# Local-attention heads paired across row halves, and one stationary operand for the high and low parts of the low-rank columns

## The chip, the core and the metric

The kernel runs on one core of one Trainium2 chip. The metric is device time in microseconds, the median over runs of one execution. A core has a matrix engine (TensorE, PE in the rows, with its weight loads listed apart as PEld), a vector engine (VectorE, DVE), a scalar engine (ScalarE, ACT), GpSimd (POOL), and SyncE (SP), which here issues nearly all transfers. Each engine works through its own instructions in order and waits on semaphores that others raise.

## What is computed

Two layers run over 512 tokens of width 1024, all in float32. A layer projects the normalized tokens with one wide matrix, feeds four mixers from the columns of that projection, gates and merges their outputs, and then runs a mixture of 32 experts. Two pieces matter here:

```python
log_a = jax.nn.log_sigmoid((a_lr @ w_a2 + b_a)) / GLA_TAU     # a_lr: 16 columns of u @ W_in
# sliding-window attention: 4 query heads, 2 key/value heads, width 64, window 128
s = einsum('bkgnqd,bknsd->bkgnqs', qb, kb) * HD ** -0.5        # per block of 128 queries: 256 keys
p = exp(s - m); denom = sum(p) + exp(sink - m)
o = einsum('bkgnqs,bknsd->bkgnqd', p, vb) / denom
```

Query head h uses key/value head h // 2. The branch outputs (four heads of 64, so 256 wide) go through `w_branch[i]` to width 1024, are multiplied by a sigmoid gate and summed.

## The kernel before

**Split products.** Large products are kept near float32 accuracy by splitting each operand into a high part, rounded to the matrix engine's fast 4-byte type fp32r, and a low part, the rest. The function `mm3` (L554) issues three products for each: high by high (L556), high by low (L557) and low by high (L558). `uH` and `uL` hold the normalized tokens, turned so that the model width lies on the partitions. `raw`, `ringH` and `ringL` are a ring of four slots of weights: `raw` as loaded, `ringH` the high part (made by ACT in `split_h`, L1075), `ringL` the low part (made by POOL in `split_l`, L1345, in the same bytes as `raw`).

**The projection.** `UNITS` lists 12 units of up to 256 columns, `HALVES` cuts them into 23 halves that PE runs one after the other (`half`, L603). A half of kind "T" gives 128 columns for all 512 tokens: 8 blocks of the model width times three products of 512 tokens. Half 2 ("ga", unit 1) is the low-rank one: 128 columns are loaded and multiplied, of which the first 16 are used (`zaT`). After half 3 PE multiplies `zaT` by `wa2s` (`log_decay`, L634), which feeds the decays of the first mixer. Pieces of the mixers stand between the halves (`PIECES`, L755).

**The attention steps.** `step(s)` (L718, with a part of the same name on ACT and DVE) is a software pipeline over 32 items a layer, two at a time: 16 items of local attention, then 16 of the block attention ("moba"). `item(n)` (L65) says which head and block of 128 queries item n is. In one step PE multiplies the values of pair s-2 (L733), turns the probabilities of pair s-1 (L741) and makes the scores of pair s (L753); DVE masks the scores and finds the row maxima (L1629 to L1633), ACT takes the exponentials (L1156), DVE scales them (L1645). A score product contracts over the 64 elements of a head, so its operands take 64 of the 128 partitions: rows 0 to 63 or 64 to 127. For local attention the half is that of the key head, `h // 2`; for the block attention it is `h % 2`. The two items of a pair write two different banks. The last three halves of the projection carry steps 0 to 2, the first two branches (`branch`, L766) the others.

**Branches and experts.** A branch runs 8 times: 128 gate columns (24 products), one step, then the 256-wide branch product (6 products). `bfill` (L417) loads the branch's weights into `braw`, two buffers; `gate_fill` (L410) loads the gate columns. On SP the rounds of branches 1 and 2 are one hardware loop (L433). The output projection, the router and the experts follow; the experts' weights are streamed in, and most of their transfers are issued when PE or DVE has finished a named part.

What sets the order: every engine's program is written out by hand; there is no scheduler.

Of the kernel before, what the change touches and what calls it, by code (L numbers as in the profile page):

```python
# [21 lines left out]
RING = 4  # L22
# [8 lines left out]
N_CST = 9  # L31
# [33 lines left out]
def item(n):  # L65

    win, h, t = n < NITEMS // 2, n % 16 // 8 * 2 + n % 2, n % 8 // 2
    k0 = max(t - 1, 0) if win else 0
    return win, h, t, k0, t + 1 - k0


def trunk(nc, a, out):
# [50 lines left out]
    zaT = sb("zaT", [16, S], f32, R_T1 + 6 * KB)  # L123
# [54 lines left out]
    wa2 = small("wa2", [16, L, P])  # L178
    wa2s = small("wa2s", [16, P])
# [70 lines left out]
    branch_in = [signal(f"branch_in{x}", 16 * 8) for x in range(2)]  # L250
# [71 lines left out]

    block = ctx.enter_context(nc.Block())
# [35 lines left out]
    def _(sp):  # L359
# [7 lines left out]
        def constants():  # L367
            for dst, src in ((wa2[:], a["gla_w_a2"].rearrange("l r n -> r l n")),
                             (ba[:], a["gla_b_a"].rearrange("l n -> n l")),
# [9 lines left out]
        for lay in range(L):  # L379
# [30 lines left out]
            def gate_fill(g, u):  # L410
                slot = raw[:, u % RING, :].rearrange("p (k n) -> p k n", k=KD)

                hold(sp, bank_filled.h, bank_filled.at(lay, used_at(u - RING)) if isinstance(g, int) else bank_filled.at(lay, NH - 2 * (RING - 1)) + g * 2)
# [3 lines left out]
            def bfill(i, c):  # L417

                hold(sp, branch_filled.h, branch_filled.at(lay, 2 * c - 2) + i * 8)
                src = a["w_branch"][ds(lay, 1), ds(i, 1), :, c * 256:(c + 1) * 256].rearrange("o q (k p) n -> p (o q k) n", p=P)  # L420
                sp.dma_start(braw[c % 2][:].rearrange("p (k n) -> p k n", k=2), src).then_inc(branch_in[c % 2].h, 16)
# [11 lines left out]
            with sp.Fori(1, 3) as i:  # L433
# [117 lines left out]
    def _(pe):  # L551
# [19 lines left out]
        for lay in range(L):  # L571
# [31 lines left out]
            def half(q):  # L603
# [10 lines left out]
                if kind == "T":  # L614
# [103 lines left out]
            def step(s):  # L718
                if 2 <= s:
# [8 lines left out]
                    for i in range(item(n)[4]):  # L728
                        for n in pair_:
                            win, h, t, k0, nk = item(n)  # L730
                            o = ps[HD * (h % 2):HD * (h % 2 + 1), A[4] * 512 + t * P:A[4] * 512 + (t + 1) * P]
# [325 lines left out]
    def _(act):  # L1057
# [8 lines left out]
        for lay in range(L):  # L1066
# [8 lines left out]
            def split_h(u):  # L1075

                act.wait_ge(w_in_slot[u % RING].h, w_in_slot[u % RING].at(lay, 16 * (u // RING + 1)))
                n = 1024 if u == 1 else 2048
                fn(ringH[:, u % RING, 0:n], raw[:, u % RING, 0:n], ACT.Copy).then_inc(unit_high.h, 1)  # L1079
# [4 lines left out]
            def copy_out(q, dst, func=ACT.Copy):  # L1084
                bank_full(q)
                n = bank(q % 2) if dst.shape[0] == P else ps[0:16, (q % 2) * 512:(q % 2) * 512 + 512]
# [124 lines left out]
            def branch(i, steps):  # L1211
                for j in range(KD):
                    c, b = j // 2, (NH + j) % 2
                    if j % 2 == 0:
                        x = c % 2
                        act.wait_ge(branch_in[x].h, branch_in[x].at(lay, 16 * (c // 2 + 1)) + i * 32)
# [117 lines left out]
    def _(pool):  # L1334
# [8 lines left out]
        for lay in range(L):  # L1343

            def split_l(u):  # L1345
                n = 1024 if u == 1 else 2048
                s = u % RING
                hold(pool, unit_high.h, unit_high.at(lay, u + 1))
                gp_.tensor_tensor(ringL[:, s, 0:n], raw[:, s, 0:n], ringH[:, s, 0:n].bitcast(f32), ALU.subtract).then_inc(unit_low.h, 1)  # L1349
# [701 lines left out]
```

## Time and profile before

| | |
|---|---|
| median of 3 runs | 1491.13 us (1489.23 to 1492.7) |
| the profiled execution's own time | 1488.76 us |
| span of its trace | 1487.0 us |
| PE busy | 1401.3 us (94%) |
| DVE, ACT, POOL busy | 432.0, 474.9, 493.5 us |
| mean granted TensorE clock | 0.977 of 2.4 GHz |

The page gives busy time by engine, a view of the span in 40 slices, the transfers, the chain of work that ended last (followed back from the last instruction to what released each step) and the costliest groups of instructions. Queries of the trace give the same for a stretch, an engine or a tile. A matmul's listed duration holds its way through the array, so the durations of neighbours overlap; how long a piece of work holds the engine is read from the distance between starts, which is what the chain shows.

### The profile page before, as it was taken

What the parts mean: (1) busy time and instruction counts of PE and PEld (TensorE: products, weight loads), DVE (VectorE), ACT (ScalarE), POOL (GpSimd) and SP (SyncE); (2) the same over time, 40 slices, a digit from 0 to 9 for tenths busy, and PEclk for the clock granted to TensorE, in tenths of its full rate; (3) what the DMA queues carried; (4) which work ended last, traced back from release to release, by engine and by line L of the source; (5) the groups of instructions that cost most, each with busy time, mean ns of one, the idle gap of its engine ahead of it and who ended that gap; (6) DMA issues with size and microseconds to landing.
All of it is one profiled execution on the core that took longest, in us unless ns stands there. A gap on an engine that the chain in (4) does not pass through costs nothing.

```text
span 1487.0 us, 19004 instructions
## 1 busy us (share of the span) xinstructions
PE 1401.3 (94%) x7518; PEld 979.8 (66%) x7518; DVE 432.0 (29%) x1042; ACT 474.9 (32%) x818; POOL 493.5 (33%) x241
## 2 busy tenths in 40 slices
PE   5999999999999898988899999999999999988986
PEld 5888877788888633333388888777888875333333
DVE  3232544411122311111233335443112142121114
ACT  4522466632331111111244325666223311111112
POOL 3634433456660111111154342335566401111101
PEclk9999999999999799999999999999999998999999
DMA  6522222224375899999963223222243669999996
GB/s 239 197 86 70 87 71 72 71 72 162 106 258 206 334 409 420 419 420 416 389 233 109 78 64 101 77 72 71 71 163 129 238 237 410 415 421 419 420 414 260
DMA packets 128978, 331.22 MB, mean 223 GB/s; under 512 B 16469, under 2 KB 90245, under 8 KB 105336
## 3 DMA queue, kind: packets, MB, share of 16 engines
q1 hardware_dynamic: 120248, 314.28, 55.8%
q0 software_dynamic: 8640, 15.69, 2.8%
q8 instruction: 62, 1.02, 0.3%
q14 instruction: 28, 0.23, 0.0%
HBM read 312.16 MB, written 33.55 MB: 232 GB/s over the span
## 4 chain that ended last, share of the span: by engine, by line
PE 77%; DMA 17%; DVE 2%; ACT 1%; SPq 1%; issue 1%; POOL 1%; POOLq 0%; DVEq 0%; ACTq 0%
PE ps L556 18%; PE ps L557 17%; PE ps L558 17%; PE ps L939 13%; DMA w<-in_w 12%; DMA yb<-y_dram 2%; PE ps L753 2%; DMA x_dram<-hs 1%; PE ps L733 1%; PE ps L741 1%; PE ps L931 1%; DMA xg<-x_dram,toks 1%; PE ps L689 1%; SPq L455 1%; PE ps L850 1%
## 5 line engine op out<-in xcount | busy, mean ns | idle before, releaser
L556 PE MATMUL ps<-uH,ringH 128*128 128x512 f32 x720 | 282.0, 392 | 0.0
L557 PE MATMUL ps<-uL,ringH 128*128 128x512 f32 x720 | 280.5, 390 | 0.0
L558 PE MATMUL ps<-uH,ringL 128*128 128x512 f32 x720 | 280.3, 389 | 0.0
L939 PE MATMUL ps<-w,xT 128*64 128x512 f32 x1024 | 228.0, 597 | 16.0 <-DMA w<-in_w 13.5
L939 PEld LDWEIGHTS ps<-w,xT 128*64 128x64 f32 x1024 | 77.7, 138 | 161.4 <-issue 152.0
L1349 POOL TENSOR_TENSOR ringL<-raw,ringH 128x2048 fp32r<-128x2048 f32 (+1 forms) x31 | 137.9, 4458 | 82.9 <-ACT ringH L1079 82.9
L939 PE MATMUL ps<-w,hT 128*64 128x512 f32 x512 | 127.0, 642 | 31.3 <-DMA w<-in_w 19.5
L556 PEld LDWEIGHTS ps<-uH,ringH 128*128 128x128 f32 x720 | 135.2, 188 | 28.9 <-issue 0.7
L558 PEld LDWEIGHTS ps<-uH,ringL 128*128 128x128 f32 x720 | 135.2, 188 | 28.5
L557 PEld LDWEIGHTS ps<-uL,ringH 128*128 128x128 f32 x720 | 135.3, 188 | 27.6
L1395 POOL TENSOR_TENSOR ringL<-raw,ringH 128x2048 fp32r<-128x2048 f32 x32 | 146.9, 4592 | 5.4 <-ACT ringH L1220 5.4
L1426 POOL DMA_INDIRECT y_dram<-yy,toks x28 | 28.2, 1009 | 346.0 <-DVE yy L1883 324.9
L1294 ACT ACTIVATE silu<-ps,slot_w 128x256 f32<-128x256 f32 x32 | 15.2, 474 | 323.4 <-PE ps L939 323.3
L1398 POOL TENSOR_TENSOR merged<-merged,term 128x512 f32<-128x512 f32 x48 | 66.9, 1394 | 149.4 <-DVE term L1700 149.4
L1224 ACT ACTIVATE sig<-ps 128x512 f32<-128x512 f32 x64 | 38.3, 598 | 204.1 <-PE ps L558 204.0
L939 PEld LDWEIGHTS ps<-w,hT 128*64 128x64 f32 x512 | 38.0, 146 | 97.3 <-issue 79.3
L556 PE MATMUL ps<-ringH,uH 128*128 128x256 f32 x320 | 93.9, 294 | 3.5 <-POOL ringL L1349 2.5
L557 PE MATMUL ps<-ringL,uH 128*128 128x256 f32 x320 | 91.6, 286 | 0.0
L558 PE MATMUL ps<-ringH,uL 128*128 128x256 f32 x320 | 91.5, 286 | 0.0
L1700 DVE TENSOR_TENSOR term<-sig,ps 128x512 f32<-128x512 f32 x48 | 32.9, 686 | 198.3 <-PE ps L558 124.4
L1883 DVE SCALAR_TENSOR_TENSOR yy<-xg,first_choice,ps 128x512 f32<-128x512 f32 x56 | 39.4, 745 | 138.8 <-PE ps L939 138.8
L1839 DVE SCALAR_TENSOR_TENSOR hid<-silu,slot_w,ps 128x256 f32<-128x256 f32 x32 | 15.4, 481 | 211.5 <-ACT silu L1294 211.5
(260 smaller groups left out, 2074.0 us busy)
## 6 DMA issues: line engine op xcount, KB each, us to landing
w<-in_w SPq DMA_DIRECT2D x176, 1024.0 KB, 17.9
raw<-in_w_in SPq DMA_DIRECT2D x54, 1024.0 KB, 5.2
w<-in_w SPq DMA_DIRECT2D x32, 512.0 KB, 17.9
braw<-in_w_branch SPq DMA_DIRECT2D x32, 256.0 KB, 4.4
raw<-in_w_out SPq DMA_DIRECT2D x8, 1024.0 KB, 5.2
yb<-y_dram SPq DMA_DIRECT2D x8, 1024.0 KB, 16.0
h_dram<-hs SPq DMA_DIRECT2D x2, 2048.0 KB, 11.3
y_dram<-attT SPq DMA_DIRECT2D x8, 512.0 KB, 8.5
```

The source lines that it names most:

```text
L556: mm(o, h, rh, start=first, stop=False)
L557: mm(o, h, rl_, start=False, stop=False)
L558: return mm(o, l, rh, start=False, stop=last)
L753: mm(bank(A[n % 2], nk * P), q, k, start=True, stop=True).then_inc(scores_filled.h, 1)
L939: ins = mm(o[r], lhs[:, r], rhs[x], start=first, stop=last, skip_group_check=True)
L1224: fn(sig[:, j % 2, :], bank(b), ACT.Sigmoid).then_inc(bank_freed[b].h, 1)
L1349: gp_.tensor_tensor(ringL[:, s, 0:n], raw[:, s, 0:n], ringH[:, s, 0:n].bitcast(f32), ALU.subtract).then_inc(unit_low.h, 1)
L1395: gp_.tensor_tensor(ringL[:, s, :], raw[:, s, :], ringH[:, s, :].bitcast(f32), ALU.subtract).then_inc(unit_low.h, 1)
L1398: gp_.tensor_tensor(merged[:, j, :], merged[:, j, :], term[:, j % 2, :], ALU.add).then_inc(term_added.h, 1)
L1426: gp_.indirect_dma_start(y_dram, bass.IndirectOffsetOnAxis(toks[:, 1, p:p + 1], axis=0), yy[:], None, bounds_check=2 * S - 1, oob_is_err=F ...
L1700: v.tensor_tensor(term[:, j % 2, :], sig[:, j % 2, :], bank(A[5]), ALU.mult).then_inc(term_ready.h, 1)
L1883: last = v.scalar_tensor_tensor(yy[:, cc], xg[p % 3][:, cc], first_choice[:, p:p + 1], bank(A[c]), ALU.mult, ALU.add)
```

## The change

**Which heads form a pair.** `item(n)` gives a local-attention pair the heads h and h + 2 in place of h and h + 1. Heads h and h + 2 have different key heads, so one has its queries and keys in rows 0 to 63 and the other in rows 64 to 127. The order of the blocks, the number of items and all shapes stay. The outputs `o` now go to the column half `n % 2`, so `oH[2]` holds heads 0 and 2, `oH[3]` heads 1 and 3. The branch weights follow: for branch 1 `bfill` issues two transfers of 64 partitions in place of one of 128, the counts of `branch_in` grow, and SP's loop over branches 1 and 2 is written out.

**The low-rank half.** ACT rounds the 16 used columns of each block alone, POOL writes the low part beside it, so that slot 1 of `ringH` holds 8 blocks of 32 columns: 16 high, 16 low. PE multiplies each block by `uH` and by `uL`, 16 products with 32 output rows in place of 24 with 128. `zaT`, `wa2` and `wa2s` have 32 rows; `wa2` is loaded twice, so that the product after half 3 adds the two parts.

```diff
 def item(n):
-    win, h, t = n < NITEMS // 2, n % 16 // 8 * 2 + n % 2, n % 8 // 2
+    win, t = n < NITEMS // 2, n % 8 // 2
+    h = n % 2 * 2 + n % 16 // 8 if win else n % 16 // 8 * 2 + n % 2
...
+    def low_rank(ring, n, c):
+        return ring[:, 1, 0:KD * n].rearrange("p (k n) -> p k n", k=KD)[:, :, c:c + 16]
...
         def constants():
-            for dst, src in ((wa2[:], a["gla_w_a2"].rearrange("l r n -> r l n")),
-                             (ba[:], a["gla_b_a"].rearrange("l n -> n l")),
+            for g in range(2):
+                sp.dma_start(wa2[16 * g:16 * g + 16], a["gla_w_a2"].rearrange("l r n -> r l n"), allow_slow_non_contiguous=True).then_inc(s_cst.h, 16)
+            for dst, src in ((ba[:], a["gla_b_a"].rearrange("l n -> n l")),
...
             def bfill(i, c):
...
+                if i == 1:
+                    for g in range(2):
+                        r = slice(HD * g, HD * (g + 1))
+                        src = a["w_branch"][ds(lay, 1), 1, 2 * HD * g:2 * HD * (g + 1), c * 256:(c + 1) * 256].rearrange("o (k e) n -> e (o k) n", k=2)
+                        sp.dma_start(braw[c % 2][r].rearrange("p (k n) -> p k n", k=2), src).then_inc(branch_in[c % 2].h, 16)
+                    return
...
-            with sp.Fori(1, 3) as i:
+            for i in (1, 2):
...
-                if kind == "T":
+                if name == "ga":
+                    for k in range(KD):
+                        for y in (uH, uL):
+                            last = mm(ps[0:32, b * 512:(b + 1) * 512], ringH[:, s, 32 * k:32 * (k + 1)], y[:, k, :],
+                                      start=k == 0 and y is uH, stop=k == KD - 1 and y is uL)
+                elif kind == "T":
...
-                            o = ps[HD * (h % 2):HD * (h % 2 + 1), A[4] * 512 + t * P:A[4] * 512 + (t + 1) * P]
+                            o = ps[HD * (n % 2):HD * (n % 2 + 1), A[4] * 512 + t * P:A[4] * 512 + (t + 1) * P]
...
             def split_h(u):
...
-                n = 1024 if u == 1 else 2048
-                fn(ringH[:, u % RING, 0:n], raw[:, u % RING, 0:n], ACT.Copy).then_inc(unit_high.h, 1)
+                if u == 1:
+                    fn(low_rank(ringH, 32, 0), low_rank(raw, 128, 0), ACT.Copy).then_inc(unit_high.h, 1)
+                    return
+                fn(ringH[:, u % RING, :], raw[:, u % RING, :], ACT.Copy).then_inc(unit_high.h, 1)
...
             def split_l(u):
...
+                if u == 1:
+                    gp_.tensor_tensor(low_rank(ringH, 32, 16), low_rank(raw, 128, 0), low_rank(ringH, 32, 0).bitcast(f32), ALU.subtract).then_inc(unit_low.h, 1)
+                    return
```

On PE the program differs in the low-rank half alone. This is where it begins in layer 0, behind the last products of half 1 (256 columns); the names are the operands above, the shape is that of the result. Before:

```order
L557 MATMUL ps<-ringL_52,uH_49 128x256
L558 MATMUL ps<-ringH_53,uL_50 128x256
L556 MATMUL ps<-uH_49,ringH_53 128x512 [waits bank_freed0,unit_low]
L557 MATMUL ps<-uL_50,ringH_53 128x512
L558 MATMUL ps<-uH_49,ringL_52 128x512
L556 MATMUL ps<-uH_49,ringH_53 128x512
```

And now:

```order
L569 MATMUL ps<-ringL_52,uH_49 128x256
L570 MATMUL ps<-ringH_53,uL_50 128x256
L629 MATMUL ps<-uH_49,ringH_53 32x512 [waits bank_freed0,unit_low]
L629 MATMUL ps<-uL_50,ringH_53 32x512
L629 MATMUL ps<-uH_49,ringH_53 32x512
L629 MATMUL ps<-uL_50,ringH_53 32x512
```

The third product of each block is gone, and the result has 32 rows. The two waits are the same.

On POOL the split of unit 1 stands at the same place, in front of that of unit 2, which half 3 needs. Before:

```order
L1353 TENSOR_TENSOR rstd_148<-ms_147,cst_135 128x1 [waits mean_ready] x2
L1349 TENSOR_TENSOR ringL_52<-raw_51,ringH_53 128x1024 [waits unit_high]
L1349 TENSOR_TENSOR ringL_52<-raw_51,ringH_53 128x2048 [waits s_cst,unit_high]
L1381 MEMSET attT_90 128x2048
L1349 TENSOR_TENSOR ringL_52<-raw_51,ringH_53 128x2048 [waits unit_high] x2
```

And now:

```order
L1374 TENSOR_TENSOR rstd_148<-ms_147,cst_135 128x1 [waits mean_ready] x2
L1368 TENSOR_TENSOR ringH_53<-raw_51,ringH_53 128x8x16 [waits unit_high]
L1370 TENSOR_TENSOR ringL_52<-raw_51,ringH_53 128x2048 [waits s_cst,unit_high]
L1402 MEMSET attT_90 128x2048
L1370 TENSOR_TENSOR ringL_52<-raw_51,ringH_53 128x2048 [waits unit_high] x2
```

The split of unit 1 shrinks from 1024 elements on each partition to 128; nothing moves past it.

On SP this is the start of branch 1's rounds, each a gate load (`raw`) and a branch-weight load (`braw`). Before, with the loop's register work (ISA, REGISTER_ALU):

```order
L433 ISA
L415 ISA [waits bank_filled]
L415 DMA raw_51<-in_w_in 128x8x256
L338 ISA
L421 ISA [waits branch_filled]
L421 DMA braw0_99<-in_w_branch 128x2x256
```

And now:

```order
L421 DMA raw_51<-in_w_in 128x8x256 [waits bank_filled]
L430 DMA braw0_99<-in_w_branch 64x2x256 [waits branch_filled]
L430 DMA braw0_99<-in_w_branch 64x2x256
L421 DMA raw_51<-in_w_in 128x8x256 [waits bank_filled]
L430 DMA braw1_100<-in_w_branch 64x2x256 [waits branch_filled]
L430 DMA braw1_100<-in_w_branch 64x2x256
```

The order of the loads and the waits in front of them are the same; a branch-weight load of branch 1 is two issues.

## Rows read from the trace of the kernel before

**Rows 1.** The page, chain that ended last: shares of the span by engine
```profile
PE 77%; DMA 17%; DVE 2%; ACT 1%; SPq 1%; issue 1%; POOL 1%; POOLq 0%; DVEq 0%; ACTq 0%
```
**Rows 2.** Waits of PE, whole span: total us, times, longest
```profile
PE ps L556 <- POOL ringL L1349: 2.5, 1, 2.5
PE ps L556 <- DVE uL L1491: 1.0, 1, 1.0
```
**Rows 3.** Timeline of PE: low-rank half's first row, next half's first; both layers
```profile
36.09 0.40 PE L556 MATMUL ps<-uH,ringH 128*128 128x512 f32 x1
...
41.56 0.28 PE L556 MATMUL ps<-ringH,uH 128*128 128x256 f32 x1
...
766.49 0.40 PE L556 MATMUL ps<-uH,ringH 128*128 128x512 f32 x1
...
771.96 0.28 PE L556 MATMUL ps<-ringH,uH 128*128 128x256 f32 x1
```
**Rows 4.** Chain in order of time, score pairs: start us, us, what
```profile
163.28 0.64 PE ps L753 x4
...
170.09 1.06 PE ps L753 x4
...
231.50 0.42 PE ps L753 x4
...
239.91 0.63 PE ps L753 x4
...
257.79 1.06 PE ps L753 x4
```
**Rows 5.** Line L753, local attention: counts, duration ns min/median/max, first and last start, shapes
```profile
L753 PE MATMUL ps<-swk,swq x64: 272/376/480, 163.2 to 953.3; 64*128 64x256 f32 x48, 64*128 64x128 f32 x16
```
**Rows 6.** The chain again: a 256-column product mid-half, and one behind scores
```profile
42.31 0.12 PE ps L558
...
171.14 0.32 PE ps L556
```
**Rows 7.** Timeline of POOL and ACT: weight splits before half 3, both layers
```profile
33.54 4.62 POOL L1349 TENSOR_TENSOR ringL<-raw,ringH 128x2048 fp32r<-128x2048 f32 x1 [7.21 <-ACT ringH L1079]
...
763.26 6.97 POOL L1349 TENSOR_TENSOR ringL<-raw,ringH 128x1024 fp32r<-128x1024 f32 x2 [4.65 <-ACT ringH L1079]
...
762.04 2.85 ACT L1079 ACTIVATE ringH<-raw 128x1024 fp32r<-128x1024 f32 x2
```
**Rows 8.** SP's issues, landing of units 2 and 3, ACT's split of unit 2
```profile
6.22 2.00 SPq L375 DMA_DIRECT2D wa<-in_gla_w_a  x1
...
16.41 1.02 SPq L388 DMA_DIRECT2D raw<-in_w_in  x2
...
DMA to landing us min/median/max: 9.7/10.8/11.9
...
31.46 1.91 ACT L1079 ACTIVATE ringH<-raw 128x2048 fp32r<-128x2048 f32 x1
```
**Rows 9.** Timeline: step 0's last scaled probabilities, step 1's first turns
```profile
168.63 0.29 DVE L1645 TENSOR_SCALAR pr<-pr,rden 128x128 f32<-128x128 f32 x1
...
169.70 0.38 PE L741 MATMUL ps<-cst,pr 128*128 128x128 f32 x2
```
**Rows 10.** Line L421, branch-weight loads: issue to landing
```profile
DMA to landing us min/median/max: 2.6/4.4/6.8
```
**Rows 11.** Stretches (PE, PEld, DVE, ACT, POOL, granted clock, DMA), and one PE row
```profile
74.00:111.00 37.00, 37.00 (x316) 31.22 (x315) 13.92 (x26) 8.53 (x12) 12.76 (x4) 1.00 0.27 84
...
490.00:500.00 10.00, 8.27 (x37) 7.93 (x37) 5.27 (x30) 1.31 (x3) 0.03 (x1) 0.50 1.00 346
...
490.06 1.90 PE L850 MATMUL ps<-wr,hTt 128*128 128x40 f32 x8
```
**Rows 12.** Waits of SP's queue, 395 to 520 us, and the chain at 488 us
```profile
SPq L338 <- PE ps L558: 62.6, 6, 19.6
...
488.44 10.52 DMA x_dram<-hs
```

More of the change, by code:

```diff
@@ L30 @@
 NH = len(HALVES)
-N_CST = 9
+N_CST = 10
 NITEMS = 2 * HEADS * NT
@@ L122, in trunk @@
     vv = sb("vv", [P, NT, 256], f32, R_T1 + 10 * KB)
-    zaT = sb("zaT", [16, S], f32, R_T1 + 6 * KB)
+    zaT = sb("zaT", [32, S], f32, R_T1 + 6 * KB)
     sr = sb("sr", [P, NT, 256], f32, R_T1 + 14 * KB)
@@ L177, in trunk @@
     cdec, nhalf = cst[:, 512:513], cst[:, 520:536]
-    wa2 = small("wa2", [16, L, P])
-    wa2s = small("wa2s", [16, P])
+    wa2 = small("wa2", [32, L, P])
+    wa2s = small("wa2s", [32, P])
     ba = small("ba", [P, L])
@@ L249, in trunk @@
     unit_low = signal("unit_low", U_ALL)
-    branch_in = [signal(f"branch_in{x}", 16 * 8) for x in range(2)]
+    branch_in = [signal(f"branch_in{x}", 16 * 10) for x in range(2)]
     branch_high = signal("branch_high", 16)
@@ L411, in gate_fill @@
                 slot = raw[:, u % RING, :].rearrange("p (k n) -> p k n", k=KD)
-                hold(sp, bank_filled.h, bank_filled.at(lay, used_at(u - RING)) if isinstance(g, int) else bank_filled.at(lay, NH - 2 * (RING - 1)) + g * 2)
+                hold(sp, bank_filled.h, bank_filled.at(lay, used_at(u - RING) if g < 6 or g >= 14 else NH - 2 * (RING - 1) + g * 2))
                 src = a["w_in"][ds(lay, 1), :, ds(g * 256 + COL["gate"], 256)].rearrange("o (k p) n -> p (o k) n", p=P)
@@ L1085, in copy_out @@
                 bank_full(q)
-                n = bank(q % 2) if dst.shape[0] == P else ps[0:16, (q % 2) * 512:(q % 2) * 512 + 512]
+                n = bank(q % 2) if dst.shape[0] == P else ps[0:32, (q % 2) * 512:(q % 2) * 512 + 512]
                 fn(dst, n, func).then_inc(bank_freed[q % 2].h, 1)
@@ L1215, in branch @@
                         x = c % 2
-                        act.wait_ge(branch_in[x].h, branch_in[x].at(lay, 16 * (c // 2 + 1)) + i * 32)
+                        act.wait_ge(branch_in[x].h, branch_in[x].at(lay, 32 * i + (32 if i > 1 else 0) + (32 if i == 1 else 16) * (c // 2 + 1)))
                         fn(bH[x][:], braw[x][:], ACT.Copy).then_inc(branch_high.h, 1)
@@ L1345, in split_l @@
             def split_l(u):
-                n = 1024 if u == 1 else 2048
                 s = u % RING
                 hold(pool, unit_high.h, unit_high.at(lay, u + 1))
-                gp_.tensor_tensor(ringL[:, s, 0:n], raw[:, s, 0:n], ringH[:, s, 0:n].bitcast(f32), ALU.subtract).then_inc(unit_low.h, 1)
+                if u == 1:
+                    gp_.tensor_tensor(low_rank(ringH, 32, 16), low_rank(raw, 128, 0), low_rank(ringH, 32, 0).bitcast(f32), ALU.subtract).then_inc(unit_low.h, 1)
+                    return
+                gp_.tensor_tensor(ringL[:, s, :], raw[:, s, :], ringH[:, s, :].bitcast(f32), ALU.subtract).then_inc(unit_low.h, 1)
             def norm_scale(n):
```

## Prediction

> **What bounds the kernel now.** I read the chain of waits first. PE holds 77% of it, transfers 17%, the other engines a per cent or two each [rows 1]. The next question is where in the program PE waits, since time taken from PE counts only where PE is the one that is late. The list of PE's waits has two rows on the lines of the projection, and both lie at the front of a layer: 2.5 us once for the first low part of the weights, 1.0 us once for the last low part of the tokens [rows 2]. No wait of PE stands between half 2 of the projection and the end of the branches, in either layer. There the chain is PE from piece to piece, so a PE piece that gets shorter brings forward everything behind it, until another engine is late. Two pieces are at stake, the low-rank half and the score pairs of local attention.
>
> **The low-rank half.** Its first product starts at 36.09 us and the next half's at 41.56, in layer 1 at 766.49 and 771.96 [rows 3]: 5.47 us for 24 products, 0.228 each. All products stream 512 tokens, before and after, and I take their time to go by that and not by the number of stationary columns. So 16 products take 16 x 0.228 = 3.65 us, and 1.82 us goes from each layer. What the trace does not show is an fp32r product with 32 stationary columns following another one on the same columns. What bounds it from both sides: the best case is the same distance, 1.82 us gained. The nearest cost is the change of form at the half's two ends: a first 256-column product behind the scores holds PE 0.32 us, one within a half 0.12 [rows 6], so 0.20 us for one change, and 0 to 0.4 us for the two that are new here. I take 0.2, the middle, since those 0.20 us are also a change between number formats, which does not occur here. That leaves 1.62 us a layer. A far bound: if every weight load lay open behind its product, 16 loads of at most the 0.2 us of that row would make it a loss of 1.4 us a layer (16 x 0.2 - 1.82).
>
> The Trainium skill says, on its page TensorEngine Tiling (Array Packing), under Tiling Modes, Key Properties, that changing the tiling mode drains the engine, and 32 output columns are another mode than 128; this speaks against this half of the change. The trace agrees in kind: its 0.20 us behind the scores [rows 6] is such a boundary. By the rule with that row's full price the sum below would end 0.4 us higher, without the rule 0.4 us lower.
>
> **What lies beside it.** The log-decay product keeps its 512 tokens; 32 in place of 16 contracted rows stay within one pass. Half 3 comes 1.82 us earlier and needs the low part of unit 2. In layer 0 POOL ends that at 33.54 + 4.62 = 38.16 us, PE would ask at 41.56 - 1.82 = 39.74: 1.6 us to spare. In layer 1 POOL's two splits end at 763.26 + 6.97 = 770.23, and PE would ask at 770.14 [rows 3, 7]. That would be 0.1 us late if POOL's share stayed; but the first of the two splits falls from 1024 elements to 128, and ACT's pair, 2.85 us, loses most of 2.85 - 1.91 = 0.94 [rows 7, 8]. ACT then ends near 764.1, POOL 4.62 later near 768.7, 1.4 us ahead. I cost this edit at nothing; without that cover it costs 0.1 us.
>
> The second load of `wa2` is one more issue on SP, ahead of the loads of units 2 and 3 and the store of `hs`; the first one holds SP 2.00 us. Those loads are issued from 16.41 us and land 9.7 to 11.9 us after their issues, so by 16.41 + 1.02 + 11.9 = 29.3 us at the latest; ACT turns to unit 2 at 31.46, after work for the token tiles [rows 8]. Between 0 and 2.0 us later there is still no wait, since 2.1 us of slack is left on ACT and 1.6 more on POOL. Nothing.
>
> **The scores.** Local attention's pairs hold PE 0.64 us with 128 keys and 1.06 us with 256. The block attention issues the same operation with the same operand shapes, but with its two heads in opposite row halves, and there a pair holds PE 0.42 us with 128 keys and 0.63 with 256; its 512-key pair takes 1.06, what local attention takes for 256 [rows 4]. This is the measurement of the change in the kernel itself: doubling the keys costs 0.42 us where the pair shares a row half and 0.21 where it does not, so products in opposite halves run side by side. Since `item` pairs heads h and h + 2 now, which have different key heads, I take the block attention's times: 1.06 - 0.63 = 0.43 us for each 256-key pair and 0.64 - 0.42 = 0.22 for each 128-key pair. The rows count 48 products with 256 keys and 16 with 128 [rows 5], four rows to a pair, over two layers: 12 and 4 pairs. Gain 12 x 0.43 + 4 x 0.22 = 6.04 us, 3.02 a layer. From the other side, if nothing runs side by side the gain is 0; a loss has no source, as the operations are the same.
>
> A step's softmax chain may then be late. Its tightest place is step 0: the last probabilities are scaled at 168.63 + 0.29 = 168.92 us and PE turns the first pair at 169.70 [rows 9], 0.78 us later. This pair has 128 keys, so PE comes 0.22 us earlier, and 0.56 us remain. In the other steps PE comes 0.43 us earlier, and DVE starts at most 0.1 us later, since both scores of a pair now end together. I cost that at nothing; if step 0's slack were used up everywhere, the gain would shrink by the shortfall and by no more, since a wait can only give back what was gained.
>
> The branch weights: branch 1's load is two issues of half the size. A load lands 2.6 to 6.8 us after its issue [rows 10]; its buffer was freed two rounds of two gate halves earlier, and one gate half alone is 24 products, 5.5 us at the distance above, so more than 10 us lie between. The time of the second issue, and what SP saves on the loop, are nothing against that.
>
> **Sum.** Each layer loses 1.62 + 3.02 = 4.64 us, the kernel 9.28. Does all of it reach the end? Behind the branches the chain goes over the router's transfers (10.52 us from 488.44) to the expert weights. SP issues these when PE has finished a named part, and its waits there are for PE's output projection, 62.6 us of them [rows 12]; so the stream starts earlier by as much as PE does, and layer 1 begins earlier by the same. Against the profiled execution's own 1488.76 us this gives 1479.5. That execution lies 2.4 us under the median of the three runs, 1491.13, and I carry the difference over: 1491.13 - 9.28 = 1481.9 us.
>
> **The rivals.**
> - *The scores do not overlap* (the change does not do what it says). For: nothing but that the trace has no local pair of this kind. Against: the block attention's rows with the same shapes. Left is the low-rank half: 2 x 1.62 = 3.2 us, 1487.9.
> - *The low-rank products pay more*: their weight loads lie open, each up to 0.2 us, and the half loses up to 1.4 us a layer. For: no row of this form. Against: products with other stationary shapes keep one distance throughout [rows 3]. Gain 6.04 - 2.8 to 6.04, so 1485 to 1487.9.
> - *The gain is given back*: softmax, POOL or the expert stream is late by part of it, about half of 9.3 us; 1486.5. For: the expert stage is fed by transfers, and its waits shift with every run. Against: the slacks above.
> - *Slower*: TensorE's clock falls in the low-rank half, which now uses a quarter of the columns. From 490 to 500 us, with 37 small products, the granted clock is 0.50, the 1.2 GHz level, and 8 products of 40 columns take 1.90 us [rows 11]; behind it the time doubles. Priced here: the half's 3.65 us and half 3's 5.84 (41.56 to the decay product, 48 products of 0.12 each plus ends) would double, 9.5 us a layer, 19.0 in all; less 9.3 gained it ends at 1500.8. It decides from the point where a layer loses 4.64 us, that is the half itself and 1.0 us of the next. Against: from 74 to 111 us, where the first mixer's many small products stand among the halves, the clock is 1.00, the 2.4 GHz level [rows 11]. Beside it, the Trainium skill's page TensorE: Matmul & The Clock Gate (What's actually happening) has the clock follow how busy the engine has been, which leaves open whether narrow products count less; no row here shows that alone.
>
> **How the numbers follow.** A measurement of this kernel can tell about 0.2%, 3.0 us, from no change. Forecast, both parts pay (1480 to 1485): 0.78. Scores without overlap 0.06, half of it beyond 3.0 us. Dear low-rank products 0.05. Gain given back in part 0.05, of which 0.01 leaves less than 3.0 us. Clock 0.04. The last 0.02 is no change for a reason not seen. Faster by over 0.2%: 0.78 + 0.03 + 0.05 + 0.04 = 0.90; within 0.2%: 0.03 + 0.01 + 0.02 = 0.06; slower: 0.04. The range starts where nothing is lost to the change of form (1491.13 - 9.7 = 1481.4) and the runs come out as far below their median as before (1.9 us, with a little more for the transfers): 1479.0. Its upper end takes in the dear products and the partial gains, 1487.5; the case without overlap and the clock stay out.
>
> **What would show it.** In the profile of the changed kernel: local score pairs of 0.63 and 0.42 us in the chain; 3.6 to 4.1 us from the first low-rank product to the next half in both layers; no new wait of PE on low parts of weights, on probabilities or on branch weights; the router's first transfer about 4.6 us earlier; a granted clock of 1.00 around the low-rank half. It is wrong if score pairs keep their times, if PE waits in the steps, or if the expert stage ends as late as before.

## The result, and the profile after

The changed kernel takes 1481.1 us (median of 5 runs, 1479.74 to 1485.16), the kernel before 1491.13 (5 runs, 1489.23 to 1494.33): 10.0 us less by the medians. The ratio over the runs is 0.9942 with a 95% interval of 0.993 to 0.9953, that is 8.6 us, between 7.0 and 10.4. The forecast was 9.28 us less and 1481.9. The profiled execution of after takes 1481.1 us with a span of 1479.3, against 1488.76 and 1487.0: 7.7 us between the two.

The chain of after has the shares of before to within 1% [rows 1], and PE the same two waits at the front of a layer [rows 2]. From the page and from the list of PE's waits (total us, times, longest):

```profile
PE 77%; DMA 16%; DVE 2%; SPq 1%; ACT 1%; issue 1%; POOL 1%; POOLq 0%; DVEq 0%; ACTq 0%
```

```profile
PE ps L568 <- POOL ringL L1370: 2.5, 1, 2.5
PE ps L568 <- DVE uL L1512: 1.0, 1, 1.0
```

So on the lines of the projection no wait came in the place of the work that went; the list has none on the score and turn lines either. The three products of `mm3` are now the lines L568 to L570, the low-rank products L629, the scores L770, their turns L758.

The timeline of PE at the two ends of the low-rank half, layer 0 and then layer 1 (start, us, engine, line, operation); it answers to [rows 3]:

```profile
34.34 0.28 PE L570 MATMUL ps<-ringH,uL 128*128 128x256 f32 x1
34.46 0.39 PE L629 MATMUL ps<-uH,ringH 128*32 128x512 f32 x1
34.69 0.39 PE L629 MATMUL ps<-uL,ringH 128*32 128x512 f32 x1
...
37.94 0.40 PE L629 MATMUL ps<-uL,ringH 128*32 128x512 f32 x1
38.17 0.28 PE L568 MATMUL ps<-ringH,uH 128*128 128x256 f32 x1
...
762.74 0.39 PE L629 MATMUL ps<-uH,ringH 128*32 128x512 f32 x1
...
766.45 0.28 PE L568 MATMUL ps<-ringH,uH 128*128 128x256 f32 x1
```

From the first low-rank product to the next half it is 3.71 us in both layers, 0.232 for each of 16 products; before it was 5.47. That is 1.76 us a layer. The first product starts 0.12 us after the last one of half 1, and the next half 0.23 behind the last, each the usual distance behind a product of that size: neither end shows a price.

The chain in order of time, score pairs of local attention (start, us, what), against [rows 4]:

```profile
163.06 0.42 PE ps L770 x4
169.63 0.63 PE ps L770 x4
177.16 0.63 PE ps L770 x4
```

The pairs have the block attention's times. The stretch of the steps, from the first output turn ahead of step 0 to the start of the last value products, was 148.99 us before (148.98 in layer 1) and is 145.88 in both layers now: 3.11 us a layer. Its ends in PE's timeline of layer 0, before and then after:

```profile
162.24 1.03 PE L707 MATMUL ps<-cst,on 128*128 128x128 f32 x8
...
311.23 1.09 PE L733 MATMUL ps<-prT,mv 128*64 128x128 f32 x16
```

```profile
162.02 1.03 PE L724 MATMUL ps<-cst,on 128*128 128x128 f32 x8
...
307.90 1.09 PE L750 MATMUL ps<-prT,mv 128*64 128x128 f32 x16
```

The two edits together are thus 2 x (1.76 + 3.11) = 9.74 us.

Why do the two profiled executions differ by 7.7 only? Followed along PE's starts, after stands against before at -1.63 us when the low-rank half begins (34.46 against 36.09), at -3.4 behind it, at -0.2 at step 0, at -3.3 behind the steps, at -3.75 when layer 1's low-rank half begins (762.74 against 766.49), at -5.5 behind that, at -8.6 behind layer 1's steps, and at -7.7 at the end. Four pieces are not the edits': the front of layer 0 (-1.6), the two expert stages (-0.4 and +0.9), and 3.2 us lost ahead of step 0. The windows of 2 us there show the last (window, us, busy time of PE, PEld, DVE, ACT, POOL, granted clock, DMA share, GB/s):

```profile
142.00:144.00 2.00, 2.00 (x26) 1.56 (x24) 0.69 (x1) 0.00 (x0) 0.00 (x0) 1.00 0.22 47
144.00:146.00 2.00, 2.00 (x27) 1.80 (x23) 0.00 (x0) 0.00 (x0) 0.00 (x0) 0.90 1.02 328
146.00:148.00 2.00, 2.00 (x15) 1.78 (x14) 0.00 (x0) 0.00 (x0) 0.00 (x0) 0.50 0.45 157
148.00:150.00 2.00, 2.00 (x13) 1.98 (x10) 0.83 (x2) 1.15 (x3) 0.00 (x0) 0.50 0.00 0
150.00:152.00 2.00, 2.00 (x5) 1.54 (x6) 1.02 (x4) 1.98 (x2) 0.75 (x1) 0.50 0.00 0
152.00:154.00 2.00, 2.00 (x9) 1.61 (x8) 0.00 (x0) 0.21 (x1) 2.00 (x1) 0.90 0.00 0
```

From about 146 to 152 us the granted clock is 0.50, the 1.2 GHz level, though PE is busy throughout. PE's timeline tells what it did before:

```profile
141.99 0.39 PE L570 MATMUL ps<-uH,ringL 128*128 128x512 f32 x1
142.31 0.45 PE L704 MATMUL ps<-prev,bT 32*128 32x64 f32 x8
142.69 1.10 PE L706 MATMUL ps<-vv,attT 128*128 128x64 f32 x8
143.73 0.45 PE L704 MATMUL ps<-prev,bT 32*128 32x64 f32 x8
144.11 1.10 PE L706 MATMUL ps<-vv,attT 128*128 128x64 f32 x8
145.14 0.45 PE L704 MATMUL ps<-prev,bT 32*128 32x64 f32 x8
145.52 1.93 PE L706 MATMUL ps<-vv,attT 128*128 128x64 f32 x8
```

This is the mix-out of the retention, four bursts of 16 rows each, two rows to a small product, behind half 18; in the third burst the 8 rows of L706 take 1.93 us in place of 1.10. In the profile of before the clock is 1.00 through the same bursts, which start at 145.69 us there:

```profile
148.00:150.00 2.00, 2.00 (x26) 1.80 (x25) 0.00 (x0) 0.00 (x0) 0.00 (x0) 1.00 1.06 368
150.00:152.00 2.00, 2.00 (x20) 1.81 (x20) 0.80 (x3) 1.22 (x5) 0.00 (x0) 1.00 0.14 47
```

Whether the change causes that is one of the questions below.

### The profile page after: what moved, and what is told of

Same layout as the page of the kernel before. It is cut to its first block, busy times and chain, and to the rows that moved or that the text cites. A ratio compares the mean times of both kernels' runs of the same rounds, so it can differ in the third digit from the quotient of the medians.

```text
span 1479.3 us, 18875 instructions
## 1 busy us (share of the span) xinstructions
PE 1395.6 (94%) x7502; PEld 969.5 (66%) x7502; DVE 430.4 (29%) x1042; ACT 473.6 (32%) x818; POOL 489.8 (33%) x241
## 4 chain that ended last, share of the span: by engine, by line
PE 77%; DMA 16%; DVE 2%; SPq 1%; ACT 1%; issue 1%; POOL 1%; POOLq 0%; DVEq 0%; ACTq 0%
PE ps L568 18%; PE ps L569 17%; PE ps L570 17%; PE ps L956 13%; DMA w<-in_w 12%; DMA yb<-y_dram 2%; PE ps L770 1%; PE ps L750 1%; PE ps L758 1%; PE ps L706 1%; PE ps L948 1%; SPq L467 1%; PE ps L867 1%; DMA x_dram<-hs 1%; DMA hs<-in_x 1%
## 5 line engine op out<-in xcount | busy, mean ns | idle before, releaser
L568 PE MATMUL ps<-uH,ringH 128*128 128x512 f32 x704 | 276.1, 392 | 0.0
L569 PE MATMUL ps<-uL,ringH 128*128 128x512 f32 x704 | 274.6, 390 | 0.0
L570 PE MATMUL ps<-uH,ringL 128*128 128x512 f32 x704 | 274.5, 390 | 0.0
L1370 POOL TENSOR_TENSOR ringL<-raw,ringH 128x2048 fp32r<-128x2048 f32 x29 | 133.3, 4606 | 81.8 <-ACT ringH L1098 81.8
L568 PEld LDWEIGHTS ps<-uH,ringH 128*128 128x128 f32 x704 | 132.6, 188 | 28.6 <-issue 0.7
L570 PEld LDWEIGHTS ps<-uH,ringL 128*128 128x128 f32 x704 | 132.4, 188 | 27.9
L1416 POOL TENSOR_TENSOR ringL<-raw,ringH 128x2048 fp32r<-128x2048 f32 x32 | 147.1, 4597 | 5.4 <-ACT ringH L1239 5.4
L568 PE MATMUL ps<-ringH,uH 128*128 128x256 f32 x320 | 93.4, 292 | 3.5 <-POOL ringL L1370 2.5
L570 PE MATMUL ps<-ringH,uL 128*128 128x256 f32 x320 | 91.0, 284 | 0.0
```

The source lines that it names most:

```text
L568: mm(o, h, rh, start=first, stop=False)
L569: mm(o, h, rl_, start=False, stop=False)
L570: return mm(o, l, rh, start=False, stop=last)
L1370: gp_.tensor_tensor(ringL[:, s, :], raw[:, s, :], ringH[:, s, :].bitcast(f32), ALU.subtract).then_inc(unit_low.h, 1)
L1416: gp_.tensor_tensor(ringL[:, s, :], raw[:, s, :], ringH[:, s, :].bitcast(f32), ALU.subtract).then_inc(unit_low.h, 1)
```

## The experiments

My theory: both parts pay as summed, because PE is the chain there and nothing else is late. The rivals in question: the gain does not come from the row halves; the 32-column form has a price of its own; part of the gain is given back, now by the clock.

**The pairing alone.** The changed kernel with the low-rank part as before:

```diff
-                if name == "ga":
...
-                elif kind == "T":
+                if kind == "T":
...
-                if u == 1:
-                    fn(low_rank(ringH, 32, 0), low_rank(raw, 128, 0), ACT.Copy).then_inc(unit_high.h, 1)
...
+                n = 1024 if u == 1 else 2048
+                fn(ringH[:, u % RING, 0:n], raw[:, u % RING, 0:n], ACT.Copy).then_inc(unit_high.h, 1)
...
```

> The pairing of the heads alone; the low-rank columns go as in the kernel before, high and low weights as separate products of 16 columns. My theory: the two edits are separate stretches of TensorE's chain, so this one is worth what the score pairs save, 2 x 3.0 to 3.1 us: 6.0 to 6.2 us less than before, about 1485.0, with first products of a pair 0.42 us apart and second ones 0.63. Rival (the pairs do not lie side by side, or the probabilities arrive later than the shorter products ask): within 1 us of before. Rival (the two gains help each other, as by the time at which the weights of a later unit are ready): less than 5 us or more than 7 us.

Measured: 1485.35 us (8 runs) against 1491.75 (25 runs), 6.4 less, ratio 0.9955 (0.9938 to 0.9972). In its trace the stretch of the steps is 145.88 us in both layers, as in the full change, and the low-rank half 5.47, as before. The pairing is worth 2 x 3.11 = 6.22 us; in layer 0 no stretch between the low-rank half and the steps changed by more than 0.04 us.

**The low-rank half alone.** The changed kernel with `item` and the branch weights of before:

```diff
-    win, t = n < NITEMS // 2, n % 8 // 2
-    h = n % 2 * 2 + n % 16 // 8 if win else n % 16 // 8 * 2 + n % 2
+    win, h, t = n < NITEMS // 2, n % 16 // 8 * 2 + n % 2, n % 8 // 2
...
-                if i == 1:
-                    for g in range(2):
...
```

> The low-rank columns' high and low parts in one stationary operand alone; the heads keep their order and the sliding-window and retention scores go one after the other in pairs as before. My theory: 24 products of the low-rank half become 16 at about 0.23 us, 2 x 1.6 to 1.8 us: 3.2 to 3.6 us less than before, about 1487.7. Rival (a change of form of the stationary operand costs at each entry and exit of the half): 2 us less or none. Together with the pairing alone it should add up to what the full change saves, 9.3 to 10 us; a sum that falls short or goes beyond by over 1 us would say that the two are not separate.

Measured: 1488.34 us (12 runs), 3.4 less than the same runs of before, ratio 0.9979 (0.9969 to 0.9989). Its trace has 3.71 us for the half in both layers and 148.99 for the steps. The two parts add to 9.8 us, and the sum of their traced stretches is 9.74, as in the full change.

**Sixteen products of 128 columns.** The kernel before, with the low part of the low-rank weights left out:

```diff
-                if kind == "T":
+                if name == "ga":
+                    for k in range(KD):
+                        for y in (uH, uL):
+                            last = mm(bank(b), wH[:, k, off:off + P], y[:, k, :], start=k == 0 and y is uH,
+                                      stop=k == KD - 1 and y is uL)
+                elif kind == "T":
```

> The kernel before with only the high part of the low-rank weights: the low part is left out, and the half is 16 products with a stationary operand of 128 columns. It has as many products and moving columns as the low-rank edit alone, but never leaves the form of the products around it. If a product costs by its 512 moving columns, the two agree within 0.5 us: 3.2 to 3.7 us less than before. If the 32-column form costs something at its entry and exit, this one is faster than the low-rank edit alone by that, 0.4 to 0.8 us over both layers by the allowance that the sum made (0.2 us for each layer).

Measured: 1489.21 us (12 runs), 2.5 less, ratio 0.9982 (0.9971 to 0.9993). That is below the 3.2 to 3.7 expected, with an interval (1.0 to 4.3 us) that takes them in; the two halves in its trace are 3.45 us shorter together (1.81 and 1.64). The totals of this kernel and of the low-rank edit can't be told apart; the timeline can. PE's timeline of its half, layer 0 and then layer 1:

```profile
34.94 0.40 PE L617 MATMUL ps<-uH,ringH 128*128 128x512 f32 x1
...
38.60 0.28 PE L556 MATMUL ps<-ringH,uH 128*128 128x256 f32 x1
...
768.34 0.40 PE L617 MATMUL ps<-uH,ringH 128*128 128x512 f32 x1
...
771.76 0.39 PE L617 MATMUL ps<-uL,ringH 128*128 128x512 f32 x1
772.17 0.38 PE L556 MATMUL ps<-ringH,uH 128*128 128x256 f32 x1
```

Layer 0: 3.66 us, 0.229 a product. The form with 32 columns takes 3.71, so it costs 0.05 us a half and not the 0.2 I had set aside. Layer 1 shows something I had only argued: the last product starts at 771.76, the next half could follow 0.23 later, at 771.99, and starts at 772.17. Here POOL still splits 1024 elements of unit 1, and its timeline has

```profile
765.12 7.00 POOL L1354 TENSOR_TENSOR ringL<-raw,ringH 128x1024 fp32r<-128x1024 f32 x2 [4.65 <-ACT ringH L1084]
```

which ends at 772.12. Half 3 is 0.18 us late, where the prediction said 0.1 for a shorter half without POOL's smaller split. In the low-rank edit the first split is 128 elements, and POOL in layer 1 reads

```profile
760.57 4.64 POOL L1370 TENSOR_TENSOR ringL<-raw,ringH 128x2048 fp32r<-128x2048 f32 x1 [1.35 <-ACT ringH L1098]
```

in the changed kernel: it ends at 765.21, 1.24 us ahead of PE's 766.45.

**The pairing undone in the block attention.** The changed kernel, in which the block attention's pairs are put into one row half:

```diff
-    h = n % 2 * 2 + n % 16 // 8 if win else n % 16 // 8 * 2 + n % 2
+    h = n % 2 * 2 + n % 16 // 8
...
-                if i == 1:
+                if i in (1, 2):
...
```

> The changed kernel with the pairing of the block attention undone: its pairs become heads h and h + 2, which have their queries and keys in the same row half, and the branch weights of that branch follow in two halves as those of local attention do. Heads, shapes, counts and results stay. My theory (only whether a pair lies in opposite row halves sets its time): the pairs with 128, 256, 384 and 512 keys go from 0.42, 0.63, 0.85 and 1.06 us to 0.64, 1.06, 1.49 and 1.91 (the first two as local attention had them before the change, then 0.43 more for each further 128 keys, worked out). That is 2.14 us for four pairs, 4.3 a layer, 8.6 us in all: 1.2 us less than before, about 8.5 us above the changed kernel. Rival (the gain came from the new order of the heads or of the operands' reads, not from the row halves): the block pairs keep their times and the kernel stays about 9 us faster than before. Rival (behind longer pairs the softmax chain has more cover and gives some back): less than 7 us of loss.

Measured: 1490.63 us (12 runs) against 1491.05 (17 runs), ratio 0.9995 (0.9984 to 1.0006), that is 0.4 us less than before by the medians, between 2.4 less and 0.9 more by the interval. The chain of its layer 0:

```profile
217.00 0.63 PE ps L770 x4
225.84 0.64 PE ps L770 x4
234.46 1.06 PE ps L770 x4
243.50 1.49 PE ps L770 x4
253.43 1.91 PE ps L770 x4
```

The first row is the last local pair, still in opposite halves. The four block pairs are at 0.64, 1.06, 1.49 and 1.91, each as expected to the hundredth. The steps stretch to 150.09 us, 4.21 more than in the changed kernel (4.28 expected), so the softmax chain gave nothing back. Heads, shapes and counts are the same. The pairs now hold heads h and h + 2, the order that made the local pairs faster, and here, where it puts a pair into one row half, they are slower: this settles that the row halves make the gain and not the order of the heads, and it prices them over four sizes. Shared keys are ruled out too: in the kernel before, the two heads of a local pair read the same keys, but in the block attention every head has keys of its own, and its pairs in one row half take the same times.

**The full change again, and the clock in the mix-out.** The changed kernel once more, beside the two parts:

> The full change once more, on the same chip as its two parts. My theory: 9.7 us less than before (2 x 1.76 for the low-rank half, 2 x 3.11 for the score pairs), between 9 and 10.5. Beside it the profile is to be read for the clock granted in the retention's mix-out of layer 0: it was 0.50 from 146 to 152 us in the first profile of this kernel and 1.00 in that of before. If the drop belongs to the change, it is there again and in the parts alone that move this stretch (low-rank alone by 3.4 us, pairing alone by none); if it is chance, it is missing in some.

Measured: 1484.37 us (6 runs), 7.4 less, ratio 0.995 (0.9931 to 0.9968): 2.3 short of the traced 9.74 and below the 9 to 10.5 expected, with an interval of 4.8 to 10.3. The parts measured beside it add to 9.8, 2.4 more than this, where over 1 us was to mean that the two are not separate. The totals are too coarse to decide that; what shows that they are separate is the trace, which has the same 3.71 and 145.88. The mean clocks of its runs are 0.970 to 0.973; of before's 25 runs, 0.970 to 0.977. In its profile the mix-out of layer 0 has the drop again (0.50 from 150 to 152 us), which costs 1.6 us against the profile of before. More is lost elsewhere: its two expert stages, from the last value products to the next layer's low-rank half and to the last product, are 2.4 and 1.8 us longer than in the first profile of before (457.61 against 455.26 us, 436.76 against 435.01). So I took both kernels again.

> The kernel before once more, for its clock in the retention's mix-outs and around them (146 to 154 us, and near 880 us in layer 1). If the drop to 0.50 there comes and goes by chance, it can be there in this kernel too; if it belongs to one of the two edits, it is never there. One profile without it decides nothing.

> The kernel before a third time, for the same place and the same question as the second one.

> The changed kernel once more, for the same place: the granted clock was 0.50 from about 146 to 152 us in its two profiles so far, and in one of the two kernels with one edit alone near 880 us. If the drop is a matter of chance, it is missing in some profile of this kernel.

Measured: before 1489.89 and 1490.95 us, the changed kernel 1485.26, one run each. Without any edit the expert stages of before come out up to 1.5 and 1.7 us longer in these two profiles than in its first (456.77 and 436.68 us), so the record does not put the longer ones above on the change. The granted clock in the mix-outs of layers 0 and 1 is 1.00 in both profiles of before; in that of the changed kernel it falls to 0.50 in both layers. By then the drop looked like a part of the change. Against it stood the kernels with one part: the low-rank half alone had none, the pairing alone one in layer 1, and the sixteen products of 128 columns, which contain neither edit's form, two.

The last set tried a remedy and took the changed kernel a fourth time. The mix-out's four bursts are put between the wide products of half 18:

```diff
                         last = mm3(bank(b), wH[:, k, off:off + P], wL[:, k, off:off + P], uH[:, k, :], uL[:, k, :],
                                    k == 0, k == KD - 1)
+                        if q == 18 and k in (1, 3, 5):
+                            mix_out(1, [k // 2])
...
-                      18: lambda: mix_out(1), 20: lambda: out_transposes(1)}
+                      18: lambda: mix_out(1, [NT - 1]), 20: lambda: out_transposes(1)}
```

> The changed kernel with the retention's mix-out spread out: its four bursts (8 products with 32 rows and 8 of 64 columns each, 1.38 us) no longer stand in a row behind half 18 of the projection, but one behind each fourth of that half, between its 512-column products. Same products, same waits. In three profiles of the changed kernel the granted clock fell to 0.50 in or behind four of six mix-outs, for 1.7 to 3.4 us lost each, 3.4 us a run on the mean; in three profiles of before it fell in none of six. My theory (the clock falls because PE does 5.5 us of narrow products in a row, and the moment at which they come decides whether): between wide products it stays at 1.00, the drops go, and 3.4 us less the price of six more changes of form in the kernel for each layer (0.08 to 0.09 us each by the rows around the mix-out: 0.5 a layer, 1.0 in all) leaves about 2.4 us less than the changed kernel on the same chip. Rival (the drop has nothing to do with the bursts standing in a row): drops stay and it is 1 us slower.

> The spread kernel once more, for a second profile of the clock from 136 to 156 us and from 864 to 886: 1.00 by my theory, a drop in at least one of the two layers by the rival.

> The changed kernel on the same chip as the spread one, and a fourth profile of it for the clock in the mix-outs. Between 7 and 10 us less than before; a drop in the mix-out of at least one layer.

> The kernel before with the same spreading of the mix-out. If spreading helps by the clock alone, it has nothing to help here (no drop in six mix-outs of three profiles) and costs its changes of form: about 1 us slower than before, 1492. If it makes the kernel before faster by 2 us too, the gain of the spread change is not, or not alone, the drops that were seen.

Measured, with 17 runs of before at 1490.87: spread 1480.82 (6 runs, ratio 0.9931, 0.9917 to 0.9946) and 1479.62 in its second profile; the changed kernel as it is 1479.99 (6 runs, 0.9928, 0.9912 to 0.9943); the spreading on the kernel before 1490.76 (12 runs, 0.9998, 0.9989 to 1.0007). The spread kernels have a granted clock of 1.00 in all six mix-outs of their three profiles. But so has the changed kernel in its fourth profile, with the bursts in a row; its windows, to be set against those above:

```profile
144.00:146.00 2.00, 2.00 (x26) 1.87 (x22) 0.45 (x1) 0.00 (x0) 0.00 (x0) 1.00 0.52 125
146.00:148.00 2.00, 2.00 (x28) 1.80 (x28) 0.00 (x0) 0.00 (x0) 0.00 (x0) 1.00 1.06 364
148.00:150.00 2.00, 2.00 (x20) 1.80 (x21) 0.91 (x3) 1.32 (x5) 0.00 (x0) 1.00 0.13 43
```

I had expected a drop there and 7 to 10 us less than before, and there is no drop and 10.9 us less: the changed kernel can run without it. The spread kernel was to be 2.4 us faster than the changed one and is 0.8 slower by the medians; spread on the kernel before it was to cost 1 us, and the runs show no change. The lowest granted clock in the mix-outs, over all profiles:

| kernel | layer 0 | layer 1 |
|---|---|---|
| before, three profiles | 1.00, 1.00, 1.00 | 1.00, 1.00, 1.00 |
| changed, four profiles | 0.50, 0.50, 0.50, 1.00 | 1.00, 1.00, 0.50, 1.00 |
| pairing alone | 1.00 | 0.50 |
| low-rank half alone | 1.00 | 1.00 |
| sixteen products of 128 columns | 0.50 | 0.50 |
| block attention in one half | 1.00 | 0.50 |
| spread (two), spread on before | 1.00, 1.00, 1.00 | 1.00, 1.00, 1.00 |

What follows: the drop is no fixed cost of the change, and neither edit's form of products is needed for it. That it is rarer in the kernel before (none of six, against 8 of 16 in the other kernels with the bursts in a row) may be chance: if all 22 were alike, these six would all be free of it about once in 25 times. The moment within the span does not decide: in layer 1 the bursts start at 876.09, 876.53 and 876.09 us in the profiles of before without a drop, and at 876.36 with one in the run with sixteen wide products; in layer 0 they start at 142.69 with a drop there, and at 142.79 without one in the low-rank half alone. What does decide stays open. The spreading could show no gain, since the kernel that it was compared with had no drop in its profile. Nor do its six mix-outs at 1.00 show that it keeps the clock up: all four profiles of this last set are from one chip, and there the bursts in a row had no drop either. Its price is read from the traces: from the retention's chunk products (L685, in the spread kernel L687) to the output turns in layer 0 it is 28.54 us spread and 28.28 in a row, 0.26 a layer in place of the 0.5 expected, and the kernel before lost nothing by it that its runs show. It beats the changed kernel nowhere that I measured.

## Why the prediction was right

**The bound.** That PE is the chain from half 2 to the end of the branches held in the profiles of the changed kernel: each piece that got shorter moved everything behind it, up to the end of the branches, by its full size in both layers. No new wait on probabilities, low parts or branch weights came.

**The low-rank half.** Forecast 1.62 us a layer, that is 1.82 less 0.2 for the change of form; measured 1.76. The distance per product is 0.232 in place of 0.228, and the two ends cost nothing that shows. The allowance was the mis-sized term: 0.05 a half in place of 0.2. I had taken it from a row behind the scores [rows 6], and as I noted there, that row also changes the number format. Here all products around are of one format. The 0.20 itself was too high: the chain gives that row 0.32 us, but in PE's timeline of before the product starts at 171.07 and the next one at 171.30, 0.23 us against the usual 0.12. The far bound (open weight loads) is refuted by the weight loads themselves: PEld's first rows in the half are

```profile
34.35 0.11 PEld L629 LDWEIGHTS ps<-uH,ringH 128*32 128x32 f32 x1
34.47 0.11 PEld L629 LDWEIGHTS ps<-uL,ringH 128*32 128x32 f32 x1
34.70 0.11 PEld L629 LDWEIGHTS ps<-uH,ringH 128*32 128x32 f32 x1
```

Each starts with the product before it and is done after 0.11 us. The first lies beside a 256-column product, which holds PE 0.12 us, the others beside products that hold it 0.23. The row that the prediction set against this bound [rows 3] has products with 128 stationary columns only and had no say in it. The Trainium skill's rule on a change of tiling mode (TensorEngine Tiling (Array Packing), Tiling Modes, Key Properties) asks for a drain, a stop until the products under way are done, here at both ends; this trace shows none between these two forms, 0.12 us at the entry and 0.23 at the exit, and where page and measurement differ, the measurement decides. The profile names the active rows and columns (128*32) and not the mode that was set, so this is shown for this form of product and not for every change of mode.

**What lies beside it.** POOL's margin in layer 0 was said to be 1.6 us. Its split of unit 2 now reads

```profile
31.91 4.63 POOL L1370 TENSOR_TENSOR ringL<-raw,ringH 128x2048 fp32r<-128x2048 f32 x1 [7.93 <-ACT ringH L1098]
```

and ends at 36.54; PE asks at 38.17, 1.63 later. In layer 1 it is 1.24 in place of 1.4, and the run with sixteen wide products shows what the smaller split is worth, 0.18 us of wait. On SP the two loads of `wa2` hold the queue longer than I had said, but the issues behind them hardly move (timeline of SP's queue):

```profile
6.06 5.44 SPq L374 DMA_DIRECT2D wa<-in_gla_w_a  x2
11.54 0.43 SPq L381 DMA_DIRECT2D ba<-in_gla_b_a  x1
...
16.37 1.01 SPq L394 DMA_DIRECT2D raw<-in_w_in  x2
```

5.44 us for two is more than twice the 2.00 of [rows 8], but the load of `ba` behind them falls from 3.64 us (timeline of before, at 8.27) to 0.43, so from the first load of `wa2` to the end of that of `ba` it is 5.91 us in place of 5.69. Units 2 and 3 are issued at 16.37, 0.04 us earlier than before; counted from the queue's first issue (4.18 us against 4.46) they are 0.24 later. That is the low end of the 0 to 2.0 us that I allowed, and no wait came of it.

**The scores.** Forecast 3.02 us a layer from the block attention's rows, measured 3.11. The pairs themselves give 2.99: by the distances from start to start in layer 0, the six pairs with 256 keys held PE 6.35 us and hold it 3.80, the two with 128 keys 1.28 and 0.84. The other 0.1 is spread over the stretches between these pairs, at most 0.03 a step, and is not traced further. The tightest place was named rightly too. The last scaled probabilities of step 0, and PE's first turns, in the timeline of after against [rows 9]:

```profile
168.41 0.29 DVE L1666 TENSOR_SCALAR pr<-pr,rden 128x128 f32<-128x128 f32 x1
...
169.25 0.38 PE L758 MATMUL ps<-cst,pr 128*128 128x128 f32 x2
```

169.25 - 168.70 = 0.55 us of slack are left; 0.56 was predicted.

**Does it reach the end.** Yes, and here the prediction left something out. The router's first transfer was to start 4.6 us earlier than 488.44 [rows 12]. In the first profile of after it starts at 485.09, 3.35 earlier, and in the fourth at 483.21, 5.23 earlier:

```profile
485.09 10.58 DMA x_dram<-hs
```

```profile
483.21 10.89 DMA x_dram<-hs
```

The edits bring forward 4.87 in both. The rest is the first tile's front, which puts the low-rank half's start anywhere from 34.46 to 36.65 us in these profiles whatever the kernel, and the clock in the mix-out. My step that carried the sum over to the median took the rest of the program as fixed; with the expert stages, it moves by some 3 us either way. That the first median lies within 0.8 us of the forecast is in part luck: the three sets of runs gave 10.0, 7.4 and 10.9 us. Over all of them these pieces partly cancel: over all 18 runs of the changed kernel the median is 1482.0, over the 59 runs of before beside the experiments 1491.0. That is 9.0 us, near the 9.28 of the forecast and below the traced 9.74.

**The rivals.** No overlap: refuted by the pairs, and the block attention showed the reverse at the same prices. Dear low-rank products: refuted by the rows above. Gain given back: in part and at times, but not by softmax or POOL, on which no new wait came. The second set of runs fell 2.3 us short; its profile has 1.6 us lost by the clock and 2.4 and 1.8 us in the expert stages, which vary by nearly as much in the kernel before, so whether the change has a part in that is open. Slower by the clock: in the low-rank half and in half 3 the granted clock is 1.00 in all profiles, from 20 to 60 us and from 758 to 790. The clock did fall, but in and behind other narrow products, ones that the change does not touch, and for 1.6 or 3.2 us a mix-out, 4.8 in the worst profile, not 9.5 a layer.

## What to carry to other kernels

Where PE is the chain, a price for a new arrangement is best taken from a neighbour in the same kernel that already has it: the block attention's rows gave the score pairs to the hundredth, while the allowance that was borrowed from a boundary with another number format was four times too large. Score products with 64 contracted rows belong into pairs of opposite row halves, and here which heads form a pair was free to choose for that, as long as the weights behind are loaded in the same order. Before a gain of 0.6% is read from two profiles, look for stretches in which one of them ran at the lower clock, and for stages that vary by themselves: here 3.2 us of a 9.7 us gain were hidden so.

## What the runs showed of the hardware

- Products with 32 stationary columns between products with 128, all fp32r and 512 tokens: 0.232 us each against 0.229, with no gap at entry or exit (0.12 us behind a 256-column product, 0.23 behind a 512-column one). Their weight loads take 0.11 us, those of 128 columns 0.19.
- Two fp32 products with 64 contracted rows in opposite row halves hold PE 0.42, 0.63, 0.85 and 1.06 us for 128, 256, 384 and 512 keys; in the same half 0.64, 1.06, 1.49 and 1.91. A further 128 keys cost 0.21 and 0.42.
- The granted clock can fall to 0.50 while PE is busy without a gap: it did so in 8 of 22 mix-outs with the bursts in a row, after or during 5.5 us of products with 64 moving columns, and rose again within the wide products behind. Each drop cost 1.7 or 3.4 us (what is missing to 1.00 in each 2 us window, summed). In the changed kernel's 18 runs the time tends to be longer at a lower mean clock: 1487.0 us at 0.970, 1479.4 to 1480.1 at 0.976, but also 1479.6 at 0.973; the mean is over the whole span, and a drop of 3.4 us is 0.002 of it. What decides about a drop is open.
